# Order of the decode samples' side work and of weight requests around slots 2 to 6 and 14

### Which function is being tuned?

```python
h = rmsnorm(x, g_mix) * (1.0 + scale_m) + shift_m
proj = h @ w_in                                    # 1024 x 3072
q, k, v, g_ret, x_lru, g_lru = jnp.split(proj, offs, axis=-1)   # six times 512 columns
qh = rotary(heads(q), pos)
kh = rotary(heads(k), pos) * (RET_HEAD_DIM ** -0.5)
o, s_ret_new = retention(qh, kh, heads(v), s_ret)
...                                                # group norm, gate by silu(g_ret)
xc, s_conv_lru_new = causal_dwconv(x_lru, s_conv_lru, conv_lru_w, conv_lru_b)
hl, s_h_new = rg_lru(xc, s_h, pos, w_r, b_r, w_i, b_i, lam)
lru_out = (hl * jax.nn.gelu(g_lru)).astype(x.dtype)
x = x + gate_m * (jnp.concatenate([ret_out, lru_out], axis=-1) @ w_out)
h = rmsnorm(x, g_ffn) * (1.0 + scale_f) + shift_f
u = h @ w_up_conv                                  # 1024 x 2816
gv = h @ w_up_gate
uc, s_conv_ffn_new = causal_dwconv(u, s_conv_ffn, conv_ffn_w, conv_ffn_b)
x = x + gate_f * ((jax.nn.gelu(uc) * gv) @ w_down)
```

### Which lines change?

In slot 2 the samples' gate products (64 matmuls into bank 5) go ahead of their 512-column projection and of the transposes of slot 0's retention, on TensorE and on ScalarE; ScalarE instead of VectorE copies the first half of bank 5. The samples' rotary products on VectorE, which stood at the end of slots 3 and 4, now stand in slots 2 and 5 ahead of the mask product; the samples' convolution goes from slot 5 to slot 6. On GpSimd the requests for weight group 5 and for half of group 4 are made in slot 14 around the shift of tile 18, not at the slot's end; in the tail the requests for rows 12 to 15 go ahead of those for the other half of group 4 and for part of the down weights.

```diff
@@ pe_slot @@
-    if tau >= 2:
-        pe_retT(e, B, S, F, tau - 2, ret_bank(tau - 2))
-    pe_bg(e, B, S, F, tau)
+    if tau == 2:
+        pe_bg(e, B, S, F, tau)
+        pe_retT(e, B, S, F, 0, ret_bank(0))
+    else:
+        if tau >= 2:
+            pe_retT(e, B, S, F, tau - 2, ret_bank(tau - 2))
+        pe_bg(e, B, S, F, tau)
@@ pe_bg @@
+    if tau == 2:
+        e.wait_ge(S["s_h"], 1)
+        pe_fill(e, S, F, "5", "lg")
+        ...                      # the 64 matmuls, moved here from behind the "sp" block
     if 1 <= tau <= 4:
         j = tau - 1
...
@@ act_slot @@
-    if tau >= 2:
-        act_catr(e, B, S, F, tau - 2, ret_bank(tau - 2))
-    act_bg(e, B, S, F, tau, c)
+    if tau == 2:
+        act_bg(e, B, S, F, tau, c)
+        act_catr(e, B, S, F, 0, ret_bank(0))
+    else:
+        if tau >= 2:
+            act_catr(e, B, S, F, tau - 2, ret_bank(tau - 2))
+        act_bg(e, B, S, F, tau, c)
@@ act_bg @@
+    if tau == 2:
+        e.wait_ge(S["full5"], F.up("5", "lg"))
+        e.activation(B["s_xl"][:].rearrange("p a b -> p (a b)"), B["ps5"][:, 0:4 * NS], AF.Copy).then_inc(S["s_xl"], 1)
+        e.activation(B["s_gl"][:].rearrange("p a b -> p (a b)"), B["ps5"][:, 4 * NS:8 * NS], AF.Gelu_apprx_tanh
+                     ).then_inc(S["free5"], 1)
     if 1 <= tau <= 4:
...
-    if tau == 2:
-        e.wait_ge(S["s_xl"], 1)
-        e.activation(B["s_gl"][:]...)
@@ dve_slot @@
         dve_fin(e, B, S, F, tau - 1, c)
+    if tau == 2:
+        dve_s_rope(e, B, S, F, 0, c)
+    if tau == 5:
+        dve_s_rope(e, B, S, F, 1, c)
     if tau in BG_EARLY:
@@ dve_bg @@
-    if tau == 2:
-        e.wait_ge(S["full5"], F.up("5", "lg"))
-        e.tensor_copy(B["s_xl"][:].rearrange("p a b -> p (a b)"), B["ps5"][:, 0:4 * NS]).then_inc(S["s_xl"], 1)
-    if tau in (3, 4):
-        dve_s_rope(e, B, S, F, tau - 3, c)
-    if tau == 5:
+    if tau == 6:
         dve_s_conv(e, B, S, c)
@@ pool_slot @@
+    if tau == 14:
+        e.wait_ge(S["full4"], F.up("4", "skv", 3, 3))
+        pool_load_up(e, G, B, S, 5)
     pool_shift(e, B, S, F, tau + 4)
+    if tau == 14:
+        e.wait_ge(S["d_So"], 64)
+        pool_load_up_kind(e, G, B, S, 4, "c", "w_upc")
@@ pool_tail @@
-    e.wait_ge(S["full7"], F.up("7", "srT"))
-    pool_load_up_kind(e, G, B, S, 4, "g", "w_upg")
+    for T in range(12, NT):
+        if T == 14:
+            e.wait_ge(S["full7"], F.up("7", "srT"))
+            pool_load_up_kind(e, G, B, S, 4, "g", "w_upg")
+        for bank in out_banks(T):
+            e.wait_ge(S["free" + bank], F.up(bank, "O", T))
+        e.dma_start(out=B["xr%d" % (T - 12)][:], in_=G["xp"][cols(T), :], accum_op=ALU.add).then_inc(S["d_xr%d" % (T - 12)], 16)
     e.wait_ge(S["full0"], F.up("0", "retT", NT - 1))
     e.wait_ge(S["d_rp"], 16)
     e.dma_start(out=B["wdn_hi"][:, 8:14, :], in_=wdn_rows(G, 8, 14)).then_inc(S["d_dn0"], 16)
-    for T in range(12, NT):
-        ...                      # the same requests, which stood here
@@ pool_bg @@
     if tau == 14:
-        e.wait_ge(S["full4"], F.up("4", "skv", 3, 3))
-        pool_load_up(e, G, B, S, 5)
         e.wait_ge(S["s_vpe"], 1)
         e.tensor_tensor(B["s_rs4"][:], B["s_vpe"][:], B["nhalf"][0:NS, 0:4], ALU.pow).then_inc(S["s_pow"], 1)
-        e.wait_ge(S["d_So"], 64)
-        pool_load_up_kind(e, G, B, S, 4, "c", "w_upc")
```

More of the change, by code:

```diff
@@ L802, in pe_bg @@
         pe_ada(e, B, S, F, ADA_SLOT[tau])
+    if tau == 2:
+        e.wait_ge(S["s_h"], 1)
+        pe_fill(e, S, F, "5", "lg")
+        for n in range(8):
+            for kc in range(8):
+                i = e.matmul(B["ps5"][:, n * NS:(n + 1) * NS], B["win%d" % (4 + n // 4)][:, kc, cols(n % 4)], B["s_hT"][:, kc, :],
+                             start=kc == 0, stop=kc == 7)
+        i.then_inc(S["full5"], 1)
     if 1 <= tau <= 4:
@@ L1133, in act_bg @@
         e.activation(B["s_proj"][:, cols(j, 512)], B["ps3"][0:NS, :], AF.Copy).then_inc(S["free3"], 1)
-    if tau == 2:
-        e.wait_ge(S["s_xl"], 1)
-        e.activation(B["s_gl"][:].rearrange("p a b -> p (a b)"), B["ps5"][:, 4 * NS:8 * NS], AF.Gelu_apprx_tanh
-                     ).then_inc(S["free5"], 1)
     if tau == 8:
@@ L1858, in pool_tail @@
     e.dma_start(out=B["wdn_hi"][:, 8:14, :], in_=wdn_rows(G, 8, 14)).then_inc(S["d_dn0"], 16)
-    for T in range(12, NT):
-        for bank in out_banks(T):
-            e.wait_ge(S["free" + bank], F.up(bank, "O", T))
-        e.dma_start(out=B["xr%d" % (T - 12)][:], in_=G["xp"][cols(T), :], accum_op=ALU.add).then_inc(S["d_xr%d" % (T - 12)], 16)
 def pool_cat(e, B, S, F, i):
```

### Where does the old version spend its time?

How to read it: one execution, slowest core, us unless ns; L and a number is a source line. 1 busy time by engine, 2 the same in 40 slices (tenths; PEclk the granted TensorE clock), 3 DMA queues, 4 the chain that set the end, 5 groups by cost and what they waited for, 6 DMA issues and landing times.

```text
span 939.0 us, 16108 instructions; the slowest of 8 cores (928.9 to 939.0 us)
## 1 busy us (share of the span) xinstructions
PE 830.4 (88%) x5188; PEld 413.5 (44%) x5188; DVE 563.5 (60%) x1005; ACT 423.2 (45%) x711; POOL 279.1 (30%) x394
## 2 busy tenths in 40 slices
PE   0557898899988899887999799999999999999996
PEld 0533454445444445432444554444444444444442
DVE  0065769788887788983556323676337763366643
ACT  3024868678875656771233122443314433144310
POOL 4222445555575553750120122020330103300000
PEclk9998999899999999998999799999999999999999
DMA  8999964438645656799999825100242002430012
GB/s 211 172 169 187 185 142 113 91 92 177 184 109 140 207 148 186 156 185 158 197 205 232 148 46 118 62 24 1 69 114 68 24 1 68 106 120 1 1 31 83
DMA packets 52449, 111.04 MB, mean 118 GB/s; under 512 B 10336, under 2 KB 20240, under 8 KB 51088
## 3 DMA queue, kind: packets, MB, share of 16 engines
q0 software_dynamic: 19824, 53.22, 35.5%
q1 hardware_dynamic: 32544, 56.80, 18.4%
HBM read 126.70 MB, written 21.84 MB: 158 GB/s over the span
## 4 chain that ended last, share of the span: by engine, by line
PE 63%; DMA 13%; DVE 10%; issue 6%; POOL 5%; ACT 1%; another core or an unknown queue 1%; DVEq 0%; SPq 0%; POOLq 0%; ACTq 0%
PE ps L895 15%; PE ps L899 15%; PE ps L927 11%; PE ps L655 8%; DMA sb_wg<-w_upg 4%; PE ps L778 4%; DMA sb_wada<-w_ada 3%; POOL sb_h L1818 2%; PE ps L672 2%; DMA sb_s_S<-st_ret 2%; PE ps L841 2%; DMA sb_xt<-x_scr 1%; PE ps L978 1%; DVE sb_xt L1308 1%; DVE sb_m L1342 1%
## 5 line engine op out<-in xcount | busy, mean ns | idle before, releaser
L895 PE MATMUL ps<-sb_hT,sb_wc 128*128 128x512 bf16 x704 | 168.8, 383 | 9.8 <-DMA sb_wg<-w_upg 6.5
L899 PE MATMUL ps<-sb_hT,sb_wg 128*128 128x512 bf16 x704 | 168.1, 382 | 0.2 <-DVE sb_aT L1643 0.2
L1633 DVE SCALAR_TENSOR_TENSOR sb_ac<-ps,sb_vfm,sb_ac 128x511 f32<-128x511 f32 (+1 forms) x176 | 131.8, 749 | 55.1 <-ACT sb_ac L1177 38.8
L655 PE MATMUL ps<-sb_win,sb_hT 128*128 128x512 bf16 x512 | 127.3, 404 | 9.7 <-DMA sb_win<-w_in 5.5
L895 PEld LDWEIGHTS ps<-sb_hT,sb_wc 128*128 128x128 bf16 x704 | 68.8, 99 | 93.7 <-issue 13.8
L899 PEld LDWEIGHTS ps<-sb_hT,sb_wg 128*128 128x128 bf16 x704 | 68.5, 98 | 87.0 <-issue 8.4
L1176 ACT ACTIVATE sb_ucar<-ps 128x2 f32<-128x2 f32 x88 | 15.2, 172 | 193.0 <-PE ps L895 192.6
L927 PE MATMUL ps<-sb_wdn_hi,sb_aT 128*128 128x512 bf16 x448 | 102.1, 379 | 0.0
L1818 POOL TENSOR_TENSOR sb_h<-sb_xt,sb_sh_row 128x1024 bf16<-128x1024 f32 x28 | 68.7, 2452 | 65.1 <-DVE sb_xt L1308 50.7
L1669 DVE TENSOR_TENSOR sb_yt<-ps,sb_gate_f 128x512 f32<-128x512 f32 x32 | 21.7, 690 | 110.2 <-PE ps L927 61.8
L655 PEld LDWEIGHTS ps<-sb_win,sb_hT 128*128 128x128 bf16 x512 | 50.7, 103 | 76.8 <-issue 30.9
(11 more groups left out here) (253 smaller groups left out, 1259.3 us busy)
## 6 DMA issues: line engine op xcount, KB each, us to landing
sb_wada<-w_ada POOLq DMA_DIRECT2D x12, 1024.0 KB, 16.4
sb_tab<-c_rope SPq DMA_DIRECT2D x16, 512.0 KB, 7.7
sb_xt<-x_scr SPq DMA_DIRECT2D x16, 512.0 KB, 4.3
yp<-sb_yt SPq DMA_DIRECT2D x15, 512.0 KB, 4.8
sb_xt<-xp SPq DMA_DIRECT2D x12, 512.0 KB, 6.4
sb_win<-w_in POOLq DMA_DIRECT2D x6, 1024.0 KB, 52.7
sb_x1t<-xp POOLq DMA_DIRECT2D x12, 512.0 KB, 7.7
x_scr<-sb_x1t SPq DMA_DIRECT2D x12, 512.0 KB, 6.6
```

What stands on the lines that cost most here:

```text
L655: i = e.matmul(ps, hT[:, kc, cols(T % 4)], B["win%d" % j][:, kc, :], start=kc == 0, stop=kc == 7)
L895: i = e.matmul(B["ps" + bu][:, :], wc[:, c, kc, :], B["hT0"][:, kc, :], start=kc == 0, stop=kc == 7)
L899: i = e.matmul(B["ps" + bg][:, :], wg[:, c, kc, :], B["hT0"][:, kc, :], start=kc == 0, stop=kc == 7)
L1633: i = e.scalar_tensor_tensor(ac[:, sh:512], B["ps" + bu][:, 0:512 - sh], B["vfm"][:, o:o + 1], ac[:, sh:512], ALU.mult, ALU.add)
```

### What were the times without the change?

| what | value |
|---|---|
| time, median of 3 runs (range) | 938.6 us (937.21 to 940.52) |
| the profiled execution, its time and its span | 940.6 us, 939.0 us |
| busy TensorE, VectorE, ScalarE, GpSimd | 830.4, 563.5, 423.2, 279.1 us |
| TensorE's granted clock, mean of the slowest core | 0.969 |
| first matmul of slots 3, 4, 5 and 6 | 125.09, 142.98, 163.31, 187.63 us |
| first up projection of the FFN | 408.34 us |
| 16 projection matmuls (L655) in slot 4; 8 up projections (L895) of the first pair | 3.62 us; 1.89 us |
| the samples' rotary products on VectorE, slot 3, slot 4 | 144.79 to 148.65 us, 164.92 to 168.97 us |
| share of the 16 DMA engines, 380 to 395 us, 425 to 438 us | 0.65, 1.09 |

### What was expected?

TensorE was taken to bound the kernel; 2 us in slot 2, 7 us in slots 3 to 6 and 6 us at the FFN start sum to 15 us, 938.6 to 923.6, taken as 925 us, range 918 to 933.

### Did it help?

Run time went down by 1.2%.

The changed kernel takes 0.9881 of the time of the kernel before, 95% interval 0.9834 to 0.9927: about 11 us less (7 to 16). Two of its four timed runs were disturbed (one die at a lower clock) and are left out of the ratio; the other two took 929.51 and 923.62 us. The profiled execution has a span of 928.0 us on its slowest core, where the kernel before had 939.0.

A forecast was written before the change was run, and what follows sets the result against it.

The forecast's parts named there:

- That this wait would go: FFN start: pair 4's 6.52 us wait for weight group 1 goes as group 5 is requested sooner; 6 us.
- a shorter wait elsewhere: FFN start: 1.5 us taken off the weight requests' gain for a shorter wait at another place.
- That slots 3 and 4 gain when the samples' rotary products leave them: Slots 3 and 4: most of 7.0 us of waits and about 2 us of lowered clock go; 7 us with slots 5, 6.
- the 7.0 us of waits that were to go: Slots 3 and 4: TensorE's waits for GpSimd's shift and VectorE's convolution; most of 7.0 us was to go.
- take its products in idle time: Slot 5: one set of rotary products fits idle time; 1 us left for this and slot 6's convolution.
- the gate products' early place: Slot 2: gate products run first are drained during the 512-column projection, so slot 3 starts sooner; 2 us.
- slot 6 takes the convolution from slot 5; I leave 1 us for that: Slots 5 and 6: the moved convolution and slot 5's rotary products together cost 1 us.
- The way to a slower kernel: Tail: group 4's second half lands 57 us after its request, pair 16 waits about 22 us, 945 us; slower 0.04.

### Why was the prediction right in size and direction, and where its terms were off?

**The main cause.** The changed kernel is 11 us faster mainly because the last group of up-projection weights and half of the one before it are asked for some 15 us sooner, counted against the request that waits behind them, in slot 14, where a third of the DMA engines' time was free (busy share 0.64 before, 0.90 after). They then no longer stand in the queue ahead of group 1, which the FFN's fifth pair (pair 4) needs; TensorE's wait for it, 3.3 to 7.0 us, falls to nothing in four cores and to 1.1 to 2.3 us in the others. With the requests alone moved, and all the samples' work as before, the kernel took 0.9892 of the time, 10.1 us less, and the up projections of the first FFN stage went from 123.2 to 112.7 us. With the order of the tail's requests put back and the early ones kept, they took 113.3 us: it is the early requests.

**That this wait would go** was said, and is shown. It was sized too small: 6 us, being 6 us of the wait and 1.5 us of lowered clock, less 1.5 us for a shorter wait elsewhere. The stage won 10.1 us. In core 3, which the prediction read, it won 12.3: 6.5 us of wait; 2.8 us of lowered clock behind it (the granted clock from 438 to 441 us was 0.50); and 2.7 us of a longer wait of pair 2 for VectorE and of its slower matmuls, which were not counted. A new wait elsewhere, for which 1.5 us had been taken off, did not come in that core.

**That slots 3 and 4 gain when the samples' rotary products leave them** holds: with the changed order slots 3, 4 and 5 took 16.9, 17.6 and 20.9 us where they had taken 17.9, 20.4 and 22.8. That is 5.7 us, and slot 6 gave 1.1 more; 7 had been counted. Two parts of the reading behind it do not hold. Of the 7.0 us of waits that were to go, 2.5 could not: 1.3 us for GpSimd's shift stood in slot 2, ahead of any rotary product, and 1.2 us were for VectorE's convolution of the prompt; both stayed. And slot 5 does not take its products in idle time. VectorE's 3.63 us of idle time there shrank with TensorE's delay: once the projection ahead of it took 3.62 us and not 5.77, VectorE had about 0.9 us left (an estimate from the timelines), the products took 2.3, and the next slot's first gate matmul waited 1.9 to 2.1 us, with a lowered clock behind it in six of the eight cores. In slot 2 the gate products' early place gave 1.2 us where 2 had been counted; the 2.1 us wait for the drain of bank 5 is gone, and where the rest went is open.

**The step that failed** is "slot 6 takes the convolution from slot 5; I leave 1 us for that". It cost 5.7 us: TensorE's next slot went from 18.2 to 23.9 us. The samples' convolution stands ahead of the product that frees a PSUM bank for the second half of the next projection. In core 3 it lasted there from 195.92 to 200.28 us, TensorE stood still for 3.4 us, its granted clock fell to 0.50, and the eight matmuls behind the wait took 3.57 us instead of 1.89. With the convolution cut to its first product and its cast, that slot took 18.3 us and the FFN began 5.7 us sooner. In slot 5 the same operations had stood ahead of the same product and had cost TensorE a wait of 1.28 us and no lowered clock in core 3. The larger price in slot 6 is in the main the convolution's own length, 4.36 us against 2.62, since one of its operations took 1.81 us beside a product of GpSimd; the rest, 0.4 us, is its start relative to TensorE. The other cores bear this out: in slot 5 before, where one operation was stretched by 0.5 us TensorE waited 1.7 to 1.8 us, and in the one core where it was stretched by 1.1 it waited 2.35 us and the eight matmuls took 3.07. Whether slot 6 would have kept the clock without the stretched operation was not measured.

**Why the sum still came out near**: 925 us were forecast, 927 is what the ratio makes of 938.6. That is in part luck, since two errors cancel: 4 us too little for the requests and nearly 7 us too much for the slots (9 counted, 8.0 less 5.7 won). The parts also do not add: the samples' order alone brought 6.8 us, the requests alone 10.1, both together about 11. Part of what the samples' order wins alone lies in the same wait for weights: with the requests as before, its up projections in the first FFN stage took 118.8 us, 4.4 less; with the requests moved they take 113.1 with the samples' order and 112.7 without it, so that part is already gone. By which way the samples' order alone shortens that wait is open.

**The way to a slower kernel**, the second half of a weight group landing too late behind the two output tiles that now go first, did not come: that half was asked for at 431.57 us in core 3 and landed 34.7 us later, not 57, and no core waited for it. Whether the tail's new order gains anything is open. With the old one put back, the first FFN stage's down projections took 51.1 us against 47.7, and five cores against one waited 2.2 to 3.3 us for the samples' activations; but that is one run, its 927.7 us lie between the changed kernel's 923.6 and 929.5, and the kernel before, with the same old order, took 48.0 us there.

**The slowest core sets the time.** The spans' fastest and slowest core were 928.9 and 939.0 us before, 913.7 and 928.0 after; the median core's last matmul ended 14.2 us sooner (1.1 of them ahead of slot 1's first gate matmul, which the change does not touch), the slowest core's span is 11.0 shorter. That slowest core still waited 2.3 us for the weights and reached the FFN latest of all.

### What carries over to other kernels?

A wait for a load is looked for not only at that load's request but at what stands ahead of it in the queue: other loads, needed later, which could have gone when the engines had room. Small work that is moved to another slot is priced by what its new neighbours wait for, above all by the next release of a PSUM bank, and by what other engines run beside it; here 4.4 us ahead of such a release cost TensorE 3.4 us of waiting and, after it, the clock. Idle time that was read in a stretch where another wait held everything up is not there any more once that wait is gone. Parts of a change that shorten the same wait do not add up.

### What did the runs show of the hardware that was not expected?

A small VectorE operation on two SBUF tiles, the fourth of the samples' convolution in slot 6 of the changed kernel, took 1.81 us where its like takes 0.23: it began at 196.72 us while GpSimd was writing a DMA request, GpSimd's product on two SBUF tiles ran from 197.15 to 198.43, and VectorE's operation ended at 198.53, a tenth of a microsecond after it. All eight cores show it in the changed kernel (1.81 or 1.82 us). In the kernel before, two of the samples' rotary products did the same in slots 3 and 4 (2.00 and 2.19 us instead of 0.41), each across the same product of GpSimd (timeline of VectorE, then of GpSimd, kernel before):

```profile
145.12 2.00 DVE L1590 TENSOR_TENSOR sb_s_m<-sb_s_proj,sb_s_rot 16x256 f32<-16x256 f32 x1
```

```profile
144.69 0.84 POOL L1793 DMA_DIRECT2D sb_wada<-w_ada  x1
145.56 1.28 POOL L1872 TENSOR_TENSOR sb_catl<-sb_xc,sb_gl 128x512 bf16<-128x512 f32 x1
```

So about 1.6 us of the convolution's 4.4 us in slot 6 are this collision. In slot 5 before, GpSimd stood idle during the convolution in that core and no operation was stretched; in the cores whose GpSimd still ran its product then, one was (0.67 to 1.29 us). The changed order made a second collision: in slot 4 the scale ahead of GpSimd's shift took 3.08 us instead of 1.28, across the same product, in all eight cores. The Trainium skill, page "SBUF — State Buffer", section "Who interferes with whom", says that a VectorE instruction with two SBUF inputs contends with a GpSimd instruction that reads SBUF, and that the ports which the two share are an exclusive lock; the rows agree on the product. They do not settle what held VectorE's operation, which by its usual 0.23 us would have ended before the product began, between 196.72 and 197.15 us. The DMA request in that time does not hold up every such operation: the two before it, at 196.25 and 196.39 us, also with two SBUF inputs, ran beside the same request in 0.23 and 0.22 us.
